# Adding the identity in the PSUM copy instead of on TensorE: the chunk-pair transition of an RWKV-7 scan

## The diff under test

The two identity matmuls of each pair go, and each small product starts and stops its own accumulation. The copy of the transition out of PSUM moves from ScalarE to VectorE, as an addition of a 64-column identity broadcast over the 2x4 tiles, ahead of `kp` in VectorE's order. The float32r identity tile `eye` and its two copies at the start go too.

```diff
-TAIL_ACT = (["alpha_t0", "v_t0", "alpha_t1", "v_t1", "q", "x21", "bp0", "kt0", "turn0", "bp1", "kt1", "turn1"])
+TAIL_ACT = (["alpha_t0", "v_t0", "alpha_t1", "v_t1", "q", "x21", "bp0", "kt0", "bp1", "kt1"])
...
-             "one", "inv_t", "inv", "x64", "kp0", "state00", "state01", "kp1", "state10", "state11"])
+             "one", "inv_t", "inv", "x64", "turn0", "kp0", "state00", "state01", "turn1", "kp1", "state10", "state11"])
...
-                    for c in range(2):
-                        T.matmul(ps[:, G0 + c, 0:PAIRS * HD].rearrange("p (f k) -> p f k", f=PAIRS), eye[:, 0:P],
-                                 eye[:, P:].unsqueeze(1).broadcast_to([P, PAIRS, HD]), start=True, stop=False)
...
-                                          start=False, stop=(f == PAIRS - 1))
+                                          start=True, stop=True)
...
-                    after(tl_act, f"turn{u}")
+                    after(tl_dve, f"turn{u}")
...
-                S.activation(eye[:, 0:P], ident, ACT.Copy)
-                S.activation(eye[:, P:], cst("ident64"), ACT.Copy).then_inc(set_up, 1)
...
-                    if step in ("kp0", "kp1"):
-                        u = int(step[2:])
-                        after(tl_pe, f"turn{u}")
-                        if u:
-                            after(tl_pe, "grow01")
-                        else:
-                            before(tl_pe, "grow11")
-                        copy(f"turn{u}", turn, ps[:, G0:G0 + 2, 0:PAIRS * HD].rearrange("p c (f k) -> p c f k", f=PAIRS))
...
                     if step in ("kp0", "kp1"):
                         u = int(step[2:])
+                        after(tl_pe, f"turn{u}")
+                        if u:
+                            after(tl_pe, "grow01")
+                        else:
+                            before(tl_pe, "grow11")
+                        V.tensor_tensor(turn, ps[:, G0:G0 + 2, 0:PAIRS * HD].rearrange("p c (f k) -> p c f k", f=PAIRS),
+                                        cst("ident64").unsqueeze(1).unsqueeze(1).broadcast_to([P, 2, PAIRS, HD]), ALU.add).then_inc(tl_dve.mark(f"turn{u}"), 1)
                         after(tl_pe, f"kprime{u}")
                         after(tl_act, f"kt{u}")
```

More of the change, by code:

```diff
@@ L303, in prefix_state @@
         lora_hi = sb("lora_hi", [P, RW], F32R)
-        eye = sb("eye", [P, P + HD], F32R)
         av, kkr = (sb(n, [P, PAIRS, PB]) for n in ("av", "kkr"))
@@ L358, in prefix_state @@
         tok_pe, tok_act, tok_dve = Marks(sem("token_pe"), TOK_PE), Marks(sem("token_act"), TOK_ACT), Marks(sem("token_dve"), TOK_DVE)
-        SETS = 9
+        SETS = 8
         landing = [xt[:, 4 * i:4 * i + 4, :].rearrange("p f t -> p (f t)") for i in range(2)]
```

## The computation

```python
def step(state, inp):
    r_t, w_t, k_t, v_t, kk_t, a_t = inp
    sa = jnp.einsum('bhvk,bhk->bhv', state, -kk_t)
    state = (state * w_t[:, :, None, :]
             + sa[..., None] * (kk_t * a_t)[:, :, None, :]
             + v_t[..., None] * k_t[:, :, None, :])
    y = jnp.einsum('bhvk,bhk->bhv', state, r_t)
    return state, y
```

## Where the time went without the edit

| what | value |
|---|---|
| time, median of 3 runs | 857.98 us (856.21 to 861.24) |
| span of the profiled execution | 851.8 us (slowest of 8 cores, 846.1 to 851.8) |
| TensorE matmul busy | 769.7 us, 90% |
| VectorE busy | 491.8 us, 58% |
| ScalarE busy | 428.6 us, 50% |
| chain that ended last | TensorE 76%, VectorE 13%, issue 5%, ScalarE 4% |
| L606, the identity matmuls | 32 instructions, 280 ns median each, from 99.5 to 573.7 us |

### Profiler output for the unedited kernel

One profiled execution on the slowest core, in us unless ns is written; L12 is line 12 of the kernel. 1 busy time (PEld: TensorE's weight loads), 2 busy tenths in 40 slices (PEclk: granted clock), 3 DMA queues, 4 the chain that ended last, 5 costly groups with the idle time before them and its releaser, 6 DMA issues.

```text
span 851.8 us, 34436 instructions; the slowest of 8 cores (846.1 to 851.8 us)
## 1 busy us (share of the span) xinstructions
PE 769.7 (90%) x15876; PEld 690.7 (81%) x15876; DVE 491.8 (58%) x813; ACT 428.6 (50%) x795; POOL 111.6 (13%) x217
## 2 busy tenths in 40 slices
PE   2979998998998998999998898897789999999995
PEld 2878887887987987887987897786579898989874
DVE  5465456466555566555655645735656565656666
ACT  4873463562652653743734621433465364545465
POOL 1070140140140140131210200121000000000000
PEclk9999999999998999999999899899899999999998
DMA  8730030030020020110022124014336656565851
GB/s 206 203 100 22 5 101 5 4 102 4 7 99 5 18 87 5 50 55 5 3 78 78 52 65 102 3 31 148 119 116 180 216 161 211 174 205 166 229 163 78
DMA packets 49564, 77.88 MB, mean 91 GB/s; under 512 B 4331, under 2 KB 35980, under 8 KB 49420
## 3 DMA queue, kind: packets, MB, share of 16 engines
q1 hardware_dynamic: 47376, 74.84, 29.2%
q10 hardware_dynamic: 2044, 0.84, 0.6%
HBM read 74.41 MB, written 1.64 MB: 89 GB/s over the span
## 4 chain that ended last, share of the span: by engine, by line
PE 76%; DVE 13%; issue 5%; ACT 4%; DMA 1%; SPq 0%; ACTq 0%; DVEq 0%
PE pre_ps L495 8%; PE pre_ps L496 6%; PE pre_ps L497 6%; PE pre_ps L580 6%; PE pre_ps L1674 5%; PE pre_ps L1677 5%; PE pre_ps L1678 5%; PE pre_ps L1709 4%; PE pre_ps L1706 4%; PE pre_ps L1710 4%; PE pre_ps L642 2%; DVE pre_up L1034 2%; DVE pre_xs L1070 2%; PE pre_ps L553 2%; DVE pre_ax L1036 2%
## 5 line engine op out<-in xcount | busy, mean ns | idle before, releaser
L495 PE MATMUL pre_ps<-pre_h_hi,pre_w_hi 128*128 128x256 f32 x576 | 182.6, 317 | 9.5 <-DVE pre_vz L969 4.7
L497 PE MATMUL pre_ps<-pre_h_hi,pre_w_lo 128*128 128x256 f32 x576 | 165.8, 288 | 2.0 <-issue 2.0
L496 PE MATMUL pre_ps<-pre_h_lo,pre_w_hi 128*128 128x256 f32 x576 | 166.0, 288 | 1.1 <-issue 1.1
L495 PEld LDWEIGHTS pre_ps<-pre_h_hi,pre_w_hi 128*128 128x128 f32 x576 | 112.5, 195 | 20.1 <-DVE pre_vz L969 4.9
L496 PEld LDWEIGHTS pre_ps<-pre_h_lo,pre_w_hi 128*128 128x128 f32 x576 | 113.3, 197 | 1.7 <-issue 1.7
L497 PEld LDWEIGHTS pre_ps<-pre_h_hi,pre_w_lo 128*128 128x128 f32 x576 | 113.1, 196 | 1.2 <-issue 1.2
L2008 DVE TENSOR_TENSOR w_first<-raw,w_first 128x1024 fp32r<-128x1024 f32 x55 | 67.0, 1221 | 30.6 <-ACT w_first L1793 30.4
L1793 ACT ACTIVATE w_first<-raw 128x1024 fp32r<-128x1024 f32 x55 | 57.9, 1054 | 43.0 <-PE pre_ps L1674 39.9
L580 PE MATMUL pre_ps<-pre_xs,pre_ax 32*32 32x32 f32 x5120 | 55.5, 194 | 18.6 <-DVE pre_ax L1036 9.3
L580 PEld LDWEIGHTS pre_ps<-pre_xs,pre_ax 32*32 32x32 f32 x5120 | 49.3, 105 | 27.3 <-DVE pre_ax L1036 14.6
L750 ACT ACTIVATE pre_shifted<-pre_ps,par 128x256 f32<-128x256 f32 x72 | 33.9, 470 | 66.1 <-PE pre_ps L497 65.8
(11 more groups left out here) (310 smaller groups left out, 1823.2 us busy)
## 6 DMA issues: line engine op xcount, KB each, us to landing
raw<-in_w_ff_up SPq DMA_DIRECT2D x32, 512.0 KB, 4.0
raw<-in_w_ff_down SPq DMA_DIRECT2D x32, 512.0 KB, 4.5
pre_xt<-in_x_t SPq DMA_DIRECT2D x32, 256.0 KB, 3.7
pre_xt<-in_w_in SPq DMA_DIRECT2D x11, 512.0 KB, 5.0
raw<-in_w_out SPq DMA_DIRECT2D x8, 512.0 KB, 5.4
raw<-in_w_gate SPq DMA_DIRECT2D x8, 512.0 KB, 3.7
pre_kkr<-in_x SPq DMA_DIRECT2D x6, 512.0 KB, 3.6
pre_cum<-in_x SPq DMA_DIRECT2D x6, 512.0 KB, 4.7
```

The costliest lines, as they stand in the source:

```text
L495: T.matmul(dst, wh, hi[:, k, :], start=(k == 0), stop=False)
L496: T.matmul(dst, wh, lo[:, k, :], start=False, stop=False)
L497: mm = T.matmul(dst, wl, hi[:, k, :], start=False, stop=(k == DK - 1))
```

## On the chip

The kernel needs nearly the same time, 0.44% more.

| | before | after |
|---|---|---|
| time, median of 20 runs each | 860.84 us | 864.23 us |
| ratio after to before, with its 95% interval | | 1.0044 (1.0023 to 1.0064) |
| profiled execution, slowest core | 851.8 us | 860.1 us |

The kernel became slower by 0.44%, 3.8 us. The ratio is taken over executions in the chip's faster state, so it is not the quotient of the two medians. The 20 runs of before have a higher median than the three known at the time of the prediction (857.98 us), so the ratio and not the difference from that number is the result. The time lies above the predicted range, and the direction is the other one.

The account below looks back on a forecast made before the run. The prediction took TensorE to bound the kernel where the change acts. Savings of 2.0 us at u=0, nothing at u=1 and 0.8 us allowed for waits gave -1.2 us; it forecast 856.4 us, range 853.0 to 860.0.

Parts of the forecast that it names:

- the direction: Whole kernel: slightly faster, by 1.2 us in the sum; chances 0.11 faster by over 0.5%, 0.77 within, 0.12 slower.
- hardly idles between 100 and 560 us: TensorE, with 76% of the chain that ended last, was taken to bound the kernel where the change acts.
- its first: TensorE at the pairs: work no longer issued comes off the time unless a wait takes it back; 4.0 us over 16 pairs.
- VectorE's 0.69 us handed on in each block: Scaled input and projection buffers: delay passed on in eight blocks, +5.5 - 2.0 = +3.5 us, 861.5 us; no separate chance.
- The saving: TensorE's step from last projection matmul to first small product: 0.46 us becomes 0.21 us, 0.25 us a pair.
- the addition was to fit into VectorE's idle time: At u=0, ahead of kp: 0.69 us fits into 0.81 us idle, so eight savings stay, 2.0 us.
- the saving was to be lost in a wait for `kp`: At u=1: kp ends 0.69 us later, gain starts when it did, the pair's 0.25 us is lost.
- The allowance of 0.8 us for VectorE's lateness: Projections waiting on VectorE's later work (beta, scaling of the next block's input): 0.1 us a block.
- The local sum: Over all eight blocks: 2.0 us saved at u=0 less 0.8 us for waits, -1.2 us; up to -4.0 us.

## Looking back

### Why the prediction was wrong, and what of it held

**The main cause.** The loss comes from where TensorE's instructions stand in its stream. The change takes 64 of them out (a weight load and a matmul, twice in each of 16 pairs of chunks), and every later one moves up. With four satisfied semaphore waits a pair (waits whose condition already holds, so that they only take up places) put in for them, ahead of `gain`, all else as changed, the kernel took 0.9979 (0.9949 to 1.0008) of the time before; without them it took 1.0044 (1.0018 to 1.0071) on the same chip. The same waits ahead of the small products gave 0.9985 (0.9954 to 1.0016). The two identity matmuls of each pair taken out alone, which leaves the identity out of the transition, made the kernel slower, 1.0062 (1.0030 to 1.0094); the copy moved to VectorE alone left it at 1.0010 (0.9982 to 1.0038).

**How it costs.** TensorE has waits that ended by `issue`, at fixed places of the stream, the same ones on all eight cores. Numbered over all its recorded instructions, the places lie 256 apart: 636 of 637 such waits of over 0.7 us, in eight traces, stand at a multiple of 256 plus 187 or 188, and each ended 1.20 to 1.65 us after a packet of the instruction queue. So a wait is TensorE at the end of a fetched block, with the next one late. The change slid the work by up to 32 loads and 32 matmuls past these places. Waits of 1.40 and 1.82 us came up at matmuls number 6203 and 7603, where the kernel before had none. A second execution of the changed kernel had them too (1.26 and 1.40 us), and with the satisfied waits put in they were gone. Two sums move with this, here as means of the eight cores in us, the two padded kernels with their waits ahead of the small products and ahead of `gain`:

| | before | changed, two executions | padded, two places |
|---|---|---|---|
| idle ended by issue, 120 to 480 us | 11.7 | 12.1, 10.9 | 11.0, 10.9 |
| at half clock, 120 to 480 us | 10.9 | 17.5, 20.7 | 12.0, 12.3 |
| idle ended by issue, 480 to 620 us | 5.0 | 7.9, 8.2 | 5.0, 5.6 |
| at half clock, 480 to 620 us | 16.9 | 20.0, 20.3 | 17.8, 16.7 |

Up to 480 us the idle time did not grow: it moved, and the time at half clock went up. Five blocks from near 120 us took 306.7 us before, 310.2 and 308.5 us changed, and 307.2 and 306.3 us padded. Behind 480 us both sums grew. As an estimate, if all of the 9.7 us more at half clock held full work, they cost 4.9 us; with 3.3 us more idle and 1.1 us saved this is an upper bound of some 7 us, against 3.8 us measured. How the loss splits between the two was not isolated, since no run had one without the other, and why the clock falls behind some of these waits and not behind others stays open.

**The profile before already showed it.** The page gives 18.6 us of idle time before the matmuls of L580 (the 32x32 ones) and puts only 9.3 us of it down to VectorE, the chain has 5% of issue, and the row of the clock has an 8 a third of the way through. The prediction read the stage around the identity alone and said that TensorE hardly idles between 100 and 560 us; between 60 and 620 us it idled some 45 us a core, 17 of them ended by issue.

**The step that failed** is its first: what TensorE no longer has to issue comes off the time, unless a wait takes it back. It put the effect of the removal on the rest of TensorE's stream at nothing. Taking instructions out also moved the places where the levels of 32x32 matmuls run dry, and that cost about 5 us here: 3.8 us measured plus the 1.1 us saved, or 5.6 us between the changed kernel without and with the satisfied waits on one chip. Half a block's shift of the unchanged kernel, by 128 satisfied waits at the start, changed single blocks of it by +4.3, +3.9 and -2.9 us, so the sign of such an effect is not fixed. The one way to a slower kernel that the prediction named, VectorE's 0.69 us handed on in each block for +3.5 us, has the right size for the wrong reason: the copy on VectorE alone cost 0.9 us, with an interval that holds zero. A rival of this kind, "the stall pattern of the stream shifts", would have needed a chance of its own and a wider range.

**What held.** The saving was put at 0.25 us a pair; 0.24 us was measured. At the first pair of a block (u=0) the addition was to fit into VectorE's idle time; it did in six of eight blocks. At the second (u=1) the saving was to be lost in a wait for `kp`; the way to `gain` grew by 0.27 us against 0.24 us saved. It would have been lost without the moved copy too: with the identity matmuls alone taken out, `gain` waited for ScalarE's copy, and the way to it grew by 0.24 us. Not foreseen were the seventh and eighth blocks, where VectorE has other work in front and gain at u=0 came 0.84 and 0.24 us later. The allowance of 0.8 us for VectorE's lateness was 1.1 us at these two places. The local sum was -1.2 us, and the aligned traces show -1.1 us. That these agree so closely is in part luck, since the allowance was for waits of the projections and not for these.

**The baseline.** The prediction started from a median of three runs, 857.98 us; over 20 runs it is 860.84 us. About 3 us of the 7.8 us between 856.4 us and the measured 864.23 us are this. Its own sum of -1.2 us gives 856.8 us and not 856.4 us, which makes no difference to the outcome.

### What to carry to other kernels

Where TensorE runs many small tiles, look for its `issue` waits and the dips of the granted clock behind them before a change of 1 us is priced: taking instructions out can move them and cost more than it saves. To judge such a change, time it a second time with satisfied waits in the place of what was removed, so that the positions match; here that turned 1.0044 into 0.9979. Read a series of variants with care for the same reason: a difference of half a per cent may be the position and not the idea.

### What the runs showed of the hardware

- In the small-tile stages TensorE went idle for mostly 1 to 2.4 us with nothing to wait for that the profile shows, at the same places of the program on all eight cores, in most blocks. A late instruction fetch is behind it: 636 of 637 such waits of over 0.7 us stand at instruction numbers 256 apart, and each ended 1.20 to 1.65 us after a packet of the instruction queue, which brings 16.4 KB every 3.3 to 3.9 us there. What passes in the 1.20 us between the packet's end and the first matmul is in no view.
- The Trainium skill, page "Runtime: NRT & Kernel Launch", section "Instruction fetch mechanics", states that instruction memory is refilled in 16 KiB blocks of 256 instructions and that crossing a block is mostly hidden. The sizes agree with this trace (16.4 KB a packet, waits 256 instructions apart). The second part does not hold in this kernel's dense stages: waits of 1 to 2.4 us stand at the crossings, and 0.6% of the time hung on 64 placeholders.
- The granted clock fell to half where these idle stretches lie (0.79 over 24 us, around waits of 1.04 and 1.64 us) and was 1.00 in the same window of the kernel before, on its slowest core, though it also had waits of 1.64 and 1.03 us there; these waits alone do not decide it. The Trainium skill, page "TensorE: Matmul & The Clock Gate", section "What's actually happening", states that throttled is the default and activity releases it, which fits.
- A satisfied semaphore wait is not free where TensorE's stream is what others wait for: 128 of them in a row at the start began 0.106 us apart, 13.6 us in all on one core, of which 6.8 us came on top of the idle time that was there anyway. Four ahead of the small products did not show: the step there was 0.24 us shorter than before with them and without.
